# A depthwise convolution on TensorE: four fp32 column tiles fed by shifted copies, in a two-block transformer kernel

## The chip, the cores and the metric

The kernel is one program on one core of a Trainium2 chip. The metric is the time of an execution on the device in microseconds, the median of three runs. A profiled execution of the same program, taken apart from those runs, gives the trace from which all rows below come; its times are microseconds from the start of its span.

## What is computed

The program runs two blocks on 256 latent tokens and 256 context tokens of 1024 features, in fp32. The first is a two-layer transformer block (retention, then differential attention, each with a SwiGLU network). The second has a convolution layer and an mLSTM layer, each with a squared-ReLU network. Both blocks modulate each layer's input by shifts, scales and gates that are products of a conditioning vector with `ada_w`, one set for the latent stream and one for the context stream. The part around the change, cut from the reference:

```python
def adaln(cvec, w, b):
    return jnp.split(jax.nn.silu(cvec) @ w + b, 6, axis=-1)

def conformer_conv(u, rows, w_pw1, b_pw1, w_dw, b_dw, ln_g, ln_b, w_pw2, b_pw2):
    a = u @ w_pw1 + b_pw1
    a = a[..., :CONV_DIM] * jax.nn.sigmoid(a[..., CONV_DIM:])
    a = dwconv(a..., w_dw)            # 31 taps per feature; latent rows of 64 apart, context as one row
    a = jax.nn.silu(layer_norm(a + b_dw, ln_g, ln_b))
    return a @ w_pw2 + b_pw2

gates = jnp.concatenate([q, k, v], axis=-1) @ w_gate + b_gate    # mLSTM, 16 columns
```

The last layers need the context stream only in part: the second layer of the first block reads only shift and scale of the context's modulation, and in the last layer of the second block the context passes through shift 1 and scale 1 alone.

## The kernel before, in words

The instructions of each engine are written out by hand in the order in which the engine runs them, with semaphores between engines; `w_lo_done`, `tile_done` and the like count finished steps. Names of engines in the trace: PE is TensorE, DVE VectorE, ACT ScalarE, POOL GpSimd, SP the queue that issues most DMAs.

**Products.** All large matrices are cut into 620 weight tiles of 128x1024, loaded by SP into a ring of four slots (`load_phase`, L575). ScalarE makes the high part of a tile (`hi`, L1787), VectorE the rest of it (`lo`, L2527), three tiles ahead of TensorE (`hi_ahead`, `lo_ahead`). An fp32 product is done as three products of fp32r parts, high by high, low by high and high by low (`split_mm`, L782, its three lines L784 to L786). Plain fp32 products, which show as two records each in the trace, are used for sums over features with a matrix of ones, for the gates and for score products.

**The convolution's stage.** The phase `pw1` has 16 tiles; tiles 2p and 2p+1 give the value and the gate of feature chunk p, 128 features by 512 tokens, p from 0 to 7. ScalarE takes the sigmoid of the gate, VectorE multiplies it in and writes the padded chunk `conv_in` (`conv_input`, L3231), in a ring of three slots. Each of the 31 taps is one shifted reading of that chunk times one number per feature. They are divided over three engines: TensorE does the last `PE_TAPS[p]` taps (14 in chunk 0, 10 in chunks 1 to 6, 15 in chunk 7) as products with 128x128 diagonal matrices, in split form (`conv_taps`, L1323); ScalarE does taps 0 and 1; VectorE the others, one `scalar_tensor_tensor` each (L3272), then adds TensorE's bank to its sum (`conv_z`, L3282). ScalarE writes the diagonal matrices tap by tap (`conv_diag`, L2204) and the chunk's high part, VectorE its low part (`conv_lo`, L3247). TensorE's order is pw1 tile 2, tile 3, taps of chunk 0, then tile 2p+2, taps of chunk p, feature sum of chunk p-2 (`conv_feature_sum`, L1339), tile 2p+3, and so on (loop at L1361); before the first and the last chunk it issues dummy products (`turn_over`, L806) that nothing reads. After the last feature sum come the layer norm and the phase `pw2`.

**Modulation.** VectorE multiplies each 128x1024 tile of `ada_w` with a row vector per stream and sums it (`ada_product`, L2548, `ada_tile`, L2556), two products a tile, in between its other work; `ada_finish` (L2564) adds the bias and 1 to the scales, `norm_gains` (L3310) folds them into a layer norm's gain and bias.

**Gates.** `gate_products` (L1521) forms the 16 gate columns as fp32 products whose outputs lie at partitions 0, 32, 64 and 96 of a bank, so that four of them stand in four column ranges of TensorE's array. For xc they come in eight places of the phase `ml_o` (`q_gates`, L1569), for k in two places after each of four quarters (`k_gates`, L1587). The same form, with 512 columns, stands at L1484 in the phase `up`.

Of the kernel before, what the change touches and what calls it, by code (L numbers as in the profile page):

```python
# [25 lines left out]
P = 128  # L26
D = 1024
# [12 lines left out]
PE_TAPS = [14] + [10] * 6 + [15]  # L40
ACT_TAPS = 2
PE_TAPS_MAX = max(PE_TAPS)
# [5 lines left out]
CONV_IN = CONV_ALL * CONV_PITCH  # L48
CONV_RING = 3
# [60 lines left out]
def _ada_at(n_tiles, n_ada, end):  # L110
# [15 lines left out]
SHARED = {"conv_w_hi_done": ("decay_exp", RET_HEADS),  # L126
# [52 lines left out]
          "xcl_back": ("diff_tab_in", 32),  # L179
# [15 lines left out]
def program(nc, weights, ada, c_rows_d, x_t, ctx2_t, vecs_d, consts_d, ret_rope_d, ret_decay_d, diff_tab_d, lam_d,  # L195
            b_o_d, w_gate_d, sel_d, ln_rows_d, out_d):
# [8 lines left out]
    with ctx:  # L205
# [108 lines left out]

        CIN = at("conv_in", [P, CONV_RING, CONV_IN], ARENA)
        CHI = at("conv_in_hi", [P, CONV_RING, CONV_IN], ARENA + 9 * K, F32R)
        CLO = at("conv_in_lo", [P, CONV_RING, CONV_IN], ARENA + 18 * K, F32R)
        CZ = at("conv_z", [P, 8, TOK], ARENA + 32 * K)
        CACC = at("conv_acc", [P, 4, TOK], ARENA + 48 * K)
        WDHI = at("conv_w_hi", [P, 8 * CONV_W], ARENA + 92 * K, F32R)  # L320
        WDLO = at("conv_w_lo", [P, 8 * CONV_W], ARENA + 93 * K)
        CDHI = at("conv_diag_hi", [P, 2, PE_TAPS_MAX, P], ARENA + 56 * K, F32R)
        CDLO = at("conv_diag_lo", [P, 2, PE_TAPS_MAX, P], ARENA + 72 * K, F32R)

        def conv_rows(T, p, first, n=GRID_W):

            return T[:, p % CONV_RING, :].rearrange("p (r w) -> p r w", w=CONV_PITCH)[:, :, first:first + n]

# [201 lines left out]
        def _(sp):  # L530
# [43 lines left out]

            def load_phase(ph, n_ada=0, g0=0, area=None, goes_on=False, at_tile=0):  # L575
# [65 lines left out]
            load_phase("pw1")  # L641
# [17 lines left out]
        def _(pool):  # L659
# [38 lines left out]
            pool.dma_start(X[:, :, LAT:TOK], ctx2_t).then_inc(S("x_in"), 16)  # L698

# [79 lines left out]
        def _(pe):  # L779
# [543 lines left out]
            def conv_taps(p):  # L1323

                if p >= 2:
                    pe.wait_ge(S("conv_z_done"), p - 1)
                if p in (0, DC - 1):
                    turn_over(6 if p == 0 else 4, conv_bank(p))
                pe.wait_ge(S("conv_diag_done"), p + 1)
                pe.wait_ge(S("cin_lo_done"), N("cin_lo_done", p + 1))  # L1330
                out = PS[conv_bank(p)][:, :].rearrange("p (r w) -> p r w", w=GRID_W)
                for j in range(PE_TAPS[p]):
                    first = CONV_W - PE_TAPS[p] + j
                    last = split_mm(out, (CDHI[:, p % 2, j, :], CDLO[:, p % 2, j, :]),
                                    (conv_rows(CHI, p, first), conv_rows(CLO, p, first)),
                                    j == 0, j == PE_TAPS[p] - 1)
                last.then_inc(S("conv_pe_done"), 1)
# [231 lines left out]
            def q_gates(k):  # L1569
# [17 lines left out]
            def k_gates(g, k):  # L1587
# [193 lines left out]
        def _(act):  # L1781
# [417 lines left out]
            f(WDHI[:, :], vec("w_dw", 0, 8 * CONV_W), ACT.Copy).then_inc(S("conv_w_hi_done"), 1)  # L2199
# [4 lines left out]
            def conv_diag(p):  # L2204

                if p >= 2:
# [1818 lines left out]
```

## Time and profile before

| | |
|---|---|
| median of three runs | 2981.17 us (2980.44 to 2983.12) |
| profiled execution | 2995.97 us, its span 2994.2 us |
| mean granted clock of TensorE in it | 0.999 |
| busy, share of the span | PE 99%, DVE 69%, ACT 39%, POOL 6% |
| chain that ended last | PE 89%, DVE 7%, ACT 2% |
| DMA | 478 MB moved, 160 GB/s on average |

Busy time counts instructions from their start to their modelled end; products overlap, so their pace is read from start to start. An engine's share says how full it is, not that it bounds the time; the chain of work that ended last says which engine's steps followed on each other up to the end.

### The profile page before, as it was taken

How to read it: one execution, taken by the hardware profiler on the slowest of the kernel's cores; microseconds unless marked ns; L12 is line 12 of the kernel's file. 1: busy time of each engine (PE TensorE's matmuls, PEld its weight loads, DVE VectorE, ACT ScalarE, POOL GpSimd, SP SyncE). 2: the span in 40 equal slices, each digit the busy share in tenths (PEclk: the TensorE clock that was granted, in tenths of full speed). 3: DMA queues.
4: the chain of work that ended last, by engine and by line, in shares of the span. 5: the costliest groups of instructions: out<-in, count | busy, mean ns of one | idle time of the engine just before them, and what ended most of it. 6: DMA issues, size and time to landing. Idle time of an engine off the chain costs nothing.

```text
span 2994.2 us, 40362 instructions
## 1 busy us (share of the span) xinstructions
PE 2954.5 (99%) x14459; PEld 2411.5 (81%) x14459; DVE 2079.7 (69%) x3248; ACT 1171.1 (39%) x1782; POOL 185.2 (6%) x160
## 2 busy tenths in 40 slices
PE   9999999999999999999999999999999999999998
PEld 7888678888887788977888888688877887876787
DVE  6973688877785788699898886456644622656875
ACT  3223434332144665555441323443243522323443
POOL 0300000000001000000030210000000000002120
PEclk9999999999999999999999999999999999999999
DMA  6672055756633156411266562673265622452554
GB/s 239 214 250 99 22 186 172 218 200 238 210 108 114 57 175 210 157 57 43 85 203 212 172 194 69 232 253 104 101 228 194 226 95 96 146 186 99 197 187 144
DMA packets 125092, 478.24 MB, mean 160 GB/s; under 512 B 13739, under 2 KB 13740, under 8 KB 122756
## 3 DMA queue, kind: packets, MB, share of 16 engines
q1 hardware_dynamic: 119092, 442.56, 44.2%
q0 software_dynamic: 5840, 33.51, 3.0%
q8 instruction: 105, 1.72, 0.2%
q14 instruction: 55, 0.44, 0.0%
HBM read 458.19 MB, written 17.83 MB: 159 GB/s over the span
## 4 chain that ended last, share of the span: by engine, by line
PE 89%; DVE 7%; ACT 2%; issue 1%; DMA 1%; SPq 0%; POOL 0%; DVEq 0%; ACTq 0%
PE bank L784 23%; PE bank L785 23%; PE bank L786 23%; PE bank L797 6%; PE bank L798 3%; PE bank L1715 2%; PE bank L1683 1%; PE bank L1095 1%; DVE w_lo L2530 1%; PE bank L796 1%; DVE x_res L2655 1%; ACT w_hi L1783 1%; PE bank L1042 1%; DVE x_res L2661 1%; PE bank L1201 1%
## 5 line engine op out<-in xcount | busy, mean ns | idle before, releaser
L2530 DVE TENSOR_TENSOR w_lo<-w_raw,w_hi 128x1024 fp32r<-128x1024 f32 x585 | 718.4, 1231 | 545.5 <-ACT w_hi L1783 536.6
L1783 ACT ACTIVATE w_hi<-w_raw 128x1024 fp32r<-128x1024 f32 x588 | 618.8, 1055 | 758.8 <-PE bank L786 631.0
L784 PE MATMUL bank<-h_hi,w_hi 128*128 128x512 f32 (+1 forms) x1432 | 525.7, 367 | 2.8 <-DVE h_lo L3305 1.0
L785 PE MATMUL bank<-h_lo,w_hi 128*128 128x512 f32 (+1 forms) x1432 | 518.3, 362 | 0.0
L786 PE MATMUL bank<-h_hi,w_lo 128*128 128x512 f32 (+1 forms) x1432 | 518.1, 362 | 0.0
L784 PEld LDWEIGHTS bank<-h_hi,w_hi 128*128 128x128 f32 x1432 | 270.3, 189 | 61.3 <-issue 15.8
L785 PEld LDWEIGHTS bank<-h_lo,w_hi 128*128 128x128 f32 x1432 | 270.4, 189 | 42.3 <-issue 1.2
L786 PEld LDWEIGHTS bank<-h_hi,w_lo 128*128 128x128 f32 x1432 | 270.3, 189 | 41.7
L784 PE MATMUL bank<-w_hi,xm_hi 128*128 128x512 f32 x512 | 202.3, 395 | 0.0
L786 PE MATMUL bank<-w_hi,xm_lo 128*128 128x512 f32 x512 | 199.6, 390 | 0.0
L785 PE MATMUL bank<-w_lo,xm_hi 128*128 128x512 f32 x512 | 199.3, 389 | 0.0
L797 PE MATMUL bank<-h_hi,w_hi 128*128 128x512 f32 x532 | 190.8, 398 | 2.6 <-DVE h_hi L3408 2.2
L798 PE MATMUL bank<-h_hi,w_lo 128*128 128x256 f32 x532 | 149.2, 280 | 0.0
L715 POOL TENSOR_TENSOR mlp_lo<-tmp,mlp_hi 128x512 f32 (+1 forms) x64 | 95.3, 1489 | 555.6 <-DVE tmp L3481 456.9
L784 PE MATMUL bank<-ffn_hi,w_hi 128*128 128x256 f32 (+1 forms) x360 | 120.0, 333 | 1.7 <-issue 1.7
L797 PEld LDWEIGHTS bank<-h_hi,w_hi 128*128 128x128 f32 x532 | 100.1, 188 | 24.5 <-issue 2.2
L786 PE MATMUL bank<-ffn_hi,w_lo 128*128 128x256 f32 (+1 forms) x360 | 119.7, 333 | 0.0
L785 PE MATMUL bank<-ffn_lo,w_hi 128*128 128x256 f32 (+1 forms) x360 | 119.7, 332 | 0.0
L784 PEld LDWEIGHTS bank<-w_hi,xm_hi 128*128 128x128 f32 x512 | 96.1, 188 | 24.1 <-issue 3.4
L784 PE MATMUL bank<-w_hi,h_hi 128*128 128x512 f32 x288 | 113.7, 395 | 1.6 <-DVE w_lo L2530 1.6
L786 PEld LDWEIGHTS bank<-w_hi,xm_lo 128*128 128x128 f32 x512 | 96.1, 188 | 20.5
L786 PE MATMUL bank<-w_hi,h_lo 128*128 128x512 f32 x288 | 112.2, 390 | 0.0
(451 smaller groups left out, 5615.9 us busy)
## 6 DMA issues: line engine op xcount, KB each, us to landing
w_raw<-in_weights SPq DMA_DIRECT2D x620, 512.0 KB, 4.1
ada_ring_f<-in_ada SPq DMA_DIRECT2D x56, 512.0 KB, 3.3
ada_ring_g<-in_ada SPq DMA_DIRECT2D x44, 512.0 KB, 3.3
ada_ring_b<-in_ada SPq DMA_DIRECT2D x38, 512.0 KB, 4.3
ada_ring_a<-in_ada SPq DMA_DIRECT2D x32, 512.0 KB, 3.7
ada_first<-in_ada SPq DMA_DIRECT2D x16, 512.0 KB, 15.3
v_spill<-ml_v POOLq DMA_DIRECT2D x4, 1024.0 KB, 6.5
o_spill<-ml_o_grp POOLq DMA_DIRECT2D x4, 1024.0 KB, 4.6
```

The lines of the kernel that those rows point to most:

```text
L715: pool.tensor_tensor(mlo[:, t, 0:T], tmp(s % 2, T), mhi[:, t, 0:T].bitcast(F32), SUB)\
L784: mm(out, lhs[0], rhs[0], start=start, stop=False)
L785: mm(out, lhs[0], rhs[1], start=False, stop=False)
L786: return mm(out, lhs[1], rhs[0], start=False, stop=stop)
L796: return mm(bank[:, :], lhs[0], row, start=False, stop=True)
L797: mm(bank[:, :], lhs[0], row, start=start, stop=False)
L798: return mm(cross, lhs[1], row[:, 0:LAT], start=False, stop=False)
L1042: last = mm(PS[7][:, 2 * n:2 * n + 2], ADA_RAW[:, n, k * P:(k + 1) * P], vec("c_cols", 2 * k, 2), start=k == 0, stop=k == DC - 1)
L1095: last = mm(PS[3 + t][:, :], ATT[:, a, i0:i0 + P], RV[:, v, 512 * h:512 * (h + 1)], start=n == 0, stop=n == len(keys) - 1)
L1715: last = mm(PS[6 + n % 2][:, :], MPT(h, d)[:, j, t * P:(t + 1) * P], MV2[:, j, 512 * h:512 * (h + 1)], start=i == 0, stop=i == len(keys) - 1)
L1783: return nc.scalar.activation(out, in_, func, **kw)
L2530: V.tensor_tensor(WLO[:, slot, :], RAW[:, slot, :], WHI[:, slot, :].bitcast(F32), SUB)\
```

## The change

Three parts.

**The convolution.** TensorE's taps come in sets of four neighbouring taps: 4 sets (16 taps) in chunks 0 to 6 and 8 sets (31 taps and a zero) in chunk 7. For each group i of 32 features, SP copies the group from `conv_in` to the four partition ranges of `conv_shifted`, shifted by 0 to 3 columns: sixteen DMAs of 32x752 a chunk (`conv_shifts`), put in SP's order behind weight loads. One product then has 128 rows, four shifts by 32 features, and 32 output columns, in plain fp32; the four groups go to partitions 0, 32, 64 and 96 of the bank. The weights `conv_sets` are made by eight VectorE products at the stage's start, from a table that POOL loads earlier. Gone are the diagonal matrices, and high and low parts of the chunk. In chunks 0 to 6 ScalarE does two taps and VectorE 13; in chunk 7 both do none. TensorE takes chunk p after tile 2p+3 instead of after 2p+2, and chunks 5 and 6 together after tile 15. VectorE adds TensorE's bank one chunk later than before.

**Modulation.** Products of the context stream that nothing reads are left out: in the first 32 tiles of `ffn0_in`, the 16 of `mlp0b_in` and the 8 of `mlp0b_out`; `ada_finish` and `norm_gains` are cut to what is used.

**Gates.** All eight groups of xc are issued at one place, and both groups of k after each quarter at one place.

```diff
-PE_TAPS = [14] + [10] * 6 + [15]
+CONV_SHIFTS = 4
+PE_SETS = [4] * 7 + [8]
...
+            def conv_shifts(p):
+                slot = p % CONV_RING
+                sp.wait_ge(S("pw1_a_free"), p + 1)
+                if p >= CONV_RING:
+                    sp.wait_ge(S("conv_pe_done"), p - CONV_RING + 1)
+                for i in range(4):
+                    for j in range(CONV_SHIFTS):
+                        sp.dma_start(CSHIFT[32 * j:32 * j + 32, slot, i, :], CIN[32 * i:32 * i + 32, slot, j:j + CONV_IN])\
+                            .then_inc(S(f"conv_shifted{slot}"), 16)
...
-            load_phase("pw1")
+            first = FIRST["pw1"] + SLOTS + LOOKAHEAD
+            for t in range(COUNT["pw1"]):
+                if t % 2 == 0 and t:
+                    conv_shifts(t // 2 - 1)
+                sp.wait_ge(S("w_lo_done"), first + t + 1 - SLOTS)
+                sp.dma_start(RAW[:, (first + t) % SLOTS, :], weights[first + t]).then_inc(raw_full[(first + t) % SLOTS], 16)
+            conv_shifts(DC - 1)
...
+            pool.dma_start(CTAB[:, :], conv_tab_d).then_inc(S("conv_tab_in"), 16)
...
                 if p in (0, DC - 1):
                     turn_over(6 if p == 0 else 4, conv_bank(p))
-                pe.wait_ge(S("conv_diag_done"), p + 1)
-                pe.wait_ge(S("cin_lo_done"), N("cin_lo_done", p + 1))
-                out = PS[conv_bank(p)][:, :].rearrange("p (r w) -> p r w", w=GRID_W)
-                for j in range(PE_TAPS[p]):
-                    first = CONV_W - PE_TAPS[p] + j
-                    last = split_mm(out, (CDHI[:, p % 2, j, :], CDLO[:, p % 2, j, :]),
-                                    (conv_rows(CHI, p, first), conv_rows(CLO, p, first)),
-                                    j == 0, j == PE_TAPS[p] - 1)
+                pe.wait_ge(S("conv_sets_done"), N("conv_sets_done", p + 1))
+                shifted = f"conv_shifted{p % CONV_RING}"
+                pe.wait_ge(S(shifted), N(shifted, 256 * (p // CONV_RING + 1)))
+                for n in range(PE_SETS[p]):
+                    for i in range(4):
+                        out = PS[conv_bank(p)][32 * i:32 * i + 32, :].rearrange("p (r w) -> p r w", w=GRID_W)
+                        last = mm(out, CSETS[:, 4 * p + n, i, :], conv_rows(CSHIFT[:, :, i, :], p, CONV_SHIFTS * n),
+                                  start=n == 0, stop=n == PE_SETS[p] - 1)
...
             for t in range(2, 16):
                 pw1_tile(t)
-                if t == 3:
-                    conv_taps(0)
-                if t % 2 == 0 and t >= 4:
+                if t % 2 and t < 13:
                     conv_taps(t // 2 - 1)
-                    if t >= 6:
-                        conv_feature_sum(t // 2 - 3)
+                elif t >= 6 and t % 2 == 0:
+                    conv_feature_sum(t // 2 - 3)
+            conv_taps(DC - 3)
+            conv_taps(DC - 2)
             conv_feature_sum(DC - 3)
             conv_taps(DC - 1)
...
-                if 4 <= k < 12:
-                    f = 2 * (k - 4)
-                    gate_products(2, (f, f + 1), 1, lambda n: XC[:, n, :], f == 0, f == MLC - 2)
+                    for f in range(0, MLC, 2):
+                        gate_products(2, (f, f + 1), 1, lambda n: XC[:, n, :], f == 0, f == MLC - 2)
...
-                if k in (3, 4):
-                    o = 4 * g + 2 * (k - 3)
-                    gate_products(1, (o, o + 1), 4 * (g % 2) + 1, lambda f: MK[:, f, :], k == 3, k == 4)
+                    for o in (0, 2):
+                        gate_products(1, (4 * g + o, 4 * g + o + 1), 4 * (g % 2) + 1, lambda f: MK[:, f, :], o == 0, o == 2)
...
-            def ada_product(a, tile, area):
+            def ada_product(a, tile, area, used=(0, 1)):
                 junk, _, rows = area
-                for st in range(2):
+                for st in used:
...
-                    ada_tile(t, i, s, 8, 48 + t0, AREA_G)
+                    ada_tile(t, i, s, 8, 48 + t0, AREA_G, (0, 1) if t0 else (0,))
...
+            for p in range(DC):
+                n = 4 * PE_SETS[p]
+                V.tensor_tensor(CSETS[:, 4 * p:4 * p + PE_SETS[p], :, :].rearrange("p n i c -> p (n i) c"),
+                                CTAB[:, 0:32].unsqueeze(1).broadcast_to([P, n, 32]),
+                                CTAB[:, 32 + 32 * p:32 + 32 * p + n].unsqueeze(2).broadcast_to([P, n, 32]), MUL)\
+                    .then_inc(S("conv_sets_done"), 1)
...
-                conv_lo(p)
-                for j in range(ACT_TAPS, CONV_W - PE_TAPS[p]):
+                if p == DC - 1:
+                    lo_ahead("pw1", t, t)
+                    for n in range(DC - 3, DC):
+                        conv_z(n)
+                    break
+                first = CONV_SHIFTS * PE_SETS[p] + ACT_TAPS
+                for n, j in enumerate(range(first, CONV_W)):
...
+                if 0 < p < DC - 2:
+                    conv_z(p - 1)
...
-                        ada_tile(t, i, s, 8, 120 + 32 * n, AREA_F)
+                        ada_tile(t, i, s, 8, 120 + 32 * n, AREA_F, (0,) if n else (0, 1))
...
-                            ada_tile(t, i, s, SLOTS, 168, AREA_F)
+                            ada_tile(t, i, s, SLOTS, 168, AREA_F, (0,))
```

Two places where the order of instructions changes. First VectorE: in the program before, one chunk of the convolution (here chunk 2) stands as follows.

```order
L3237 SCALAR_TENSOR_TENSOR conv_in<-bank,vecs,tmp 128x8x64
L3238 SCALAR_TENSOR_TENSOR conv_in<-bank,vecs,tmp 128x3x15
L3241 SCALAR_TENSOR_TENSOR conv_in<-bank,vecs,tmp 128x3x15
L2530 TENSOR_TENSOR w_lo<-w_raw,w_hi 128x1024 x2
L3250 TENSOR_TENSOR conv_in_lo<-conv_in,conv_in_hi 128x752
L3272 SCALAR_TENSOR_TENSOR conv_acc<-conv_in,vecs,conv_acc 128x512 x19
L3278 TENSOR_TENSOR conv_acc<-conv_acc 128x512
L3282 TENSOR_TENSOR conv_z<-conv_acc,bank 128x512
```

In the changed program the same place, with the stage's start ahead of it (line numbers are those of the changed program):

```order
L2527 TENSOR_TENSOR w_lo<-w_raw,w_hi 128x1024 x2
L3247 TENSOR_TENSOR conv_sets<-conv_tab 128x512 x7
L3247 TENSOR_TENSOR conv_sets<-conv_tab 128x1024
L3232 SCALAR_TENSOR_TENSOR conv_in<-bank,vecs,tmp 128x8x64
L3233 SCALAR_TENSOR_TENSOR conv_in<-bank,vecs,tmp 128x3x15
L3236 SCALAR_TENSOR_TENSOR conv_in<-bank,vecs,tmp 128x3x15
L3284 SCALAR_TENSOR_TENSOR conv_acc<-conv_in,vecs,conv_acc 128x512 x13
L3290 TENSOR_TENSOR conv_acc<-conv_acc 128x512
```

The conv_sets products stand ahead of the first conv_in; a chunk has 13 taps instead of 19 and no low part, and its conv_z comes one chunk later.

Second TensorE, at the end of the stage. Before, behind tile 15:

```order
L1342 MATMUL bank<-conv_z,ones 128x512
L809 MATMUL bank<-vecs,ones 128x256 x4
L784 MATMUL bank<-conv_in_hi,conv_diag_hi 128x512
L785 MATMUL bank<-conv_in_lo,conv_diag_hi 128x512
L786 MATMUL bank<-conv_in_hi,conv_diag_lo 128x512
```

In the changed program behind tile 15 (L1352 are the sets, L1359 the feature sums, L826 the dummy products):

```order
L1352 MATMUL bank<-conv_shifted,conv_sets 32x512 x32
L1359 MATMUL bank<-conv_z,ones 128x512
L826 MATMUL bank<-vecs,ones 128x256 x4
L1352 MATMUL bank<-conv_shifted,conv_sets 32x512 x32
L1359 MATMUL bank<-conv_z,ones 128x512
L826 MATMUL bank<-vecs,ones 128x256 x3
L1359 MATMUL bank<-conv_z,ones 128x512
```

Chunks 5 and 6 (32 products together) moved behind tile 15, ahead of the feature sum of chunk 5; chunk 7 has 32 products where it had 45.

## Rows read from the trace of the kernel before

**Rows 1.** the page: busy time, and the chain that ended last
```profile
PE 2954.5 (99%) x14459; PEld 2411.5 (81%) x14459; DVE 2079.7 (69%) x3248; ACT 1171.1 (39%) x1782; POOL 185.2 (6%) x160
...
PE 89%; DVE 7%; ACT 2%; issue 1%; DMA 1%; SPq 0%; POOL 0%; DVEq 0%; ACTq 0%
```

**Rows 2.** windows: us, busy us of each engine, clock, DMA share, GB/s
```profile
1252.86:1263.75 10.89, 10.89 (x51) 9.00 (x49) 1.06 (x1) 9.76 (x27) 0.00 (x0) 1.00 0.15 48
1263.75:1407.79 144.04, 142.68 (x599) 111.94 (x597) 137.81 (x206) 80.97 (x198) 0.00 (x0) 1.00 0.17 55
```

**Rows 3.** TensorE's timeline (start us, us, instruction, idle before), the first chunk
```profile
1263.75 2.75 PE L809 MATMUL bank<-vecs,ones 128*128 128x256 f32 x12
1266.97 0.47 PE L784 MATMUL bank<-conv_in_hi,conv_diag_hi 128*128 128x512 f32 x1 [0.47 <-DVE conv_in_lo L3250]
...
1277.04 0.39 PE L784 MATMUL bank<-h_hi,w_hi 128*128 128x512 f32 x1
```

**Rows 4.** TensorE's timeline, the last chunk and the feature sums
```profile
1404.78 1.02 PE L1342 MATMUL bank<-conv_z,ones 128*128 128x512 f32 x2
...
1406.93 1.02 PE L1342 MATMUL bank<-conv_z,ones 128*128 128x512 f32 x2
1407.79 1.46 PE L809 MATMUL bank<-vecs,ones 128*128 128x256 f32 x6
```

**Rows 5.** VectorE's timeline, one chunk
```profile
1278.20 0.74 DVE L3237 SCALAR_TENSOR_TENSOR conv_in<-bank,vecs,tmp 128x512 f32<-128x512 f32 x1
...
1279.32 2.36 DVE L2530 TENSOR_TENSOR w_lo<-w_raw,w_hi 128x1024 fp32r<-128x1024 f32 x2
...
1282.45 12.68 DVE L3272 SCALAR_TENSOR_TENSOR conv_acc<-conv_in,vecs,conv_acc 128x512 f32<-128x512 f32 x19
...
1296.57 0.74 DVE L3237 SCALAR_TENSOR_TENSOR conv_in<-bank,vecs,tmp 128x512 f32<-128x512 f32 x1
```

**Rows 6.** TensorE's timeline, one gate group of 512 columns, and its weight loads
```profile
1876.93 0.39 PE L786 MATMUL bank<-h_hi,w_lo 128*128 128x512 f32 x1
1877.24 1.05 PE L1484 MATMUL bank<-w_full,x_res 128*16 128x512 f32 x8
...
1878.56 0.39 PE L785 MATMUL bank<-h_lo,w_hi 128*128 128x512 f32 x1
...
1877.24 0.13 PEld L1484 LDWEIGHTS bank<-w_full,x_res 128*16 128x16 f32 x8 [0.35 <-issue]
```

**Rows 7.** ScalarE's timeline, table load, sigmoid and weight part
```profile
1259.72 1.28 ACT L1783 ACT_TABLE_LOAD   x1
1261.02 0.69 ACT L1783 ACTIVATE tmp<-bank,vecs 128x512 f32<-128x512 f32 x1
1261.60 1.05 ACT L1783 ACTIVATE w_hi<-w_raw 128x1024 fp32r<-128x1024 f32 x1
```

**Rows 8.** SP's issues (start us, us, count), and the DMA view's stores
```profile
15.78 5.83 SPq L539 DMA_DIRECT2D w_raw<-in_weights  x4
...
66.31 1.28 SPq L601 DMA_DIRECT2D w_raw<-in_weights  x3
...
out_t<-z_tok SPq DMA_DIRECT2D x4, 256.0 KB, 2.1
```

**Rows 9.** windows and TensorE's timeline around the wait at 2585
```profile
2585.00:2590.00 5.00, 2.98 (x11) 2.27 (x10) 4.77 (x7) 3.72 (x4) 0.00 (x0) 0.73 0.29 84
...
2587.42 0.80 PE L797 MATMUL bank<-xm_hi,w_hi 128*128 128x512 f32 x1 [2.02 <-DVE w_lo L2530]
...
2588.22 0.63 PE L797 MATMUL bank<-xm_hi,w_hi 128*128 128x512 f32 x1
...
2590.77 0.39 PE L797 MATMUL bank<-xm_hi,w_hi 128*128 128x512 f32 x1
```

**Rows 10.** a window with unread products, and their group on VectorE
```profile
560.00:720.00 160.00, 160.00 (x707) 132.49 (x706) 126.73 (x184) 53.64 (x65) 0.00 (x0) 1.00 0.62 204
...
L2552 DVE SCALAR_TENSOR_TENSOR ada_junk_g<-ada_ring_g,ada_rows_g 128x1024 f32<-128x1024 f32 x31 | 37.8, 1218 | 0.6 <-DMA ada_ring_g<-in_ada 0.6
```

More of the change, by code:

```diff
@@ L48 @@
 CONV_IN = CONV_ALL * CONV_PITCH
+CONV_SPAN = CONV_IN + CONV_SHIFTS
 CONV_RING = 3
@@ L2198, in _ @@
             weights_only("diff_out")
-            f(WDHI[:, :], vec("w_dw", 0, 8 * CONV_W), ACT.Copy).then_inc(S("conv_w_hi_done"), 1)
             ffn(1, LAT, 3, 3, 16)
             h_hi(4, LAT, shifts(2, 0))
-            def conv_diag(p):
-                if p >= 2:
-                    act.wait_ge(S("conv_pe_done"), p - 1)
-                for j in range(PE_TAPS[p]):
-                    tap = p * CONV_W + CONV_W - PE_TAPS[p] + j
-                    f(CDHI[:, p % 2, j, :], IDENT[:, :], ACT.Copy, scale=vec("w_dw", tap))
-                    last = f(CDLO[:, p % 2, j, :], IDENT[:, :], ACT.Copy, scale=WDLO[:, tap:tap + 1])
-                last.then_inc(S("conv_diag_done"), 1)
-            act.wait_ge(S("conv_w_lo_done"), N("conv_w_lo_done", 1))
             for t in range(16):
@@ L2217, in _ @@
                 hi_ahead("pw1", t, t)
-                if t == 0:
-                    conv_diag(0)
                 if t % 2 == 0:
@@ L2589, in early_ada @@
                             dve.wait_ge(S("ada_used"), g0 + n_ada)
-                            ada_finish(a0, a1)
+                            ada_finish(*finish)
             def last_weight(ph):
@@ L3308, in _, with norm_gains @@
                     lo_ahead("pw2", 0, 0)
-            def norm_gains(g, b, j, layer, first):
+            def norm_gains(g, b, j, layer, first, used=(0, 1)):
                 a = layer * 2 * ADA_TILES
@@ L3316, in norm_gains @@
                 a_gain, a_bias = FUSE[:, 4 * DC:5 * DC], FUSE[:, 5 * DC:6 * DC]
-                for st in range(2):
+                for st in used:
                     V.tensor_tensor(f_gain[:, st::2], sc[:, st::2], gain, MUL)
@@ L3322, in norm_gains @@
                 own(V.tensor_scalar(a_bias, bias, ALPHA, None, MUL))
-                own(V.tensor_tensor(f_bias, f_bias, sh, ADD))
+                for st in used:
+                    own(V.tensor_tensor(f_bias[:, st::2], f_bias[:, st::2], sh[:, st::2], ADD))
             lo_ahead("pw2", 1, 1)
@@ L3834, in _ @@
                 if t == 5:
-                    norm_gains("ln1_g", "ln1_b", 1, 3, 3)
+                    norm_gains("ln1_g", "ln1_b", 1, 3, 3, (0,))
                 if t == 9:
@@ L4011 @@
     w_gate = a["ml_w_gate_2"][0].reshape(3, MLC, P, 16).transpose(2, 0, 1, 3).reshape(P, 3, 256)
+    taps = np.concatenate([a["conv_w_dw_2"][0], np.zeros((1, D), f32)], axis=0)
+    taps = taps.reshape(8, CONV_SHIFTS, DC, 4, 32).transpose(1, 4, 2, 0, 3).reshape(P, -1)
+    conv_tab = np.concatenate([np.tile(np.eye(32, dtype=f32), (4, 1)), taps], axis=1)
     arrays = {"weights": weights, "ada": ada, "c_rows": c_rows, "x_t": x_t, "ctx2_t": ctx2_t, "vecs": vecs, "consts": consts,
               "ret_rope": ret_rope, "ret_decay": ret_decay, "diff_tab": diff_tab, "lam": lam, "b_o": b_o,
-              "w_gate": w_gate, "sel": sel, "ln_rows": ln_rows}
+              "w_gate": w_gate, "sel": sel, "ln_rows": ln_rows, "conv_tab": conv_tab}
     arrays = {k: np.ascontiguousarray(v) for k, v in arrays.items()}
```

92 lines of the change are left out of this document (42 added, 50 removed).

## The prediction

> **What bounds the kernel now.** I began with the shares of the page and the chain that ended last: TensorE is busy for 99% of the span and carries 89% of the chain [rows 1]. So a change is worth what it takes off TensorE's queue, less what TensorE then waits for; VectorE (69%) and ScalarE (39%) count only where TensorE waits for them. Second come the windows: the convolution's stage, from the last product of pw1 tile 3 (1263.75) to the last feature sum (1407.79), is 144.0 us, at a granted clock of 1.00, with VectorE busy for 137.8 of them [rows 2]. Third, TensorE's timeline there. Two pw1 tiles are 48 products in 10.89 us, 0.227 each [rows 2]; the first chunk's 42 tap products take 10.07 us, 0.24 each [rows 3]; the only wait of note at the start is 0.47 us behind 2.75 us of dummy products [rows 3], and the last chunk ends the stage [rows 4]. Last, VectorE's own line: one chunk is 18.4 us from conv_in to conv_in (1278.20 to 1296.57), 12.7 of them 19 taps at 0.667 [rows 5]. Both engines are full at the same pace, and the change takes work from both.
>
> **The price of four column tiles.** The kernel already does such products, in the gates. One group is four fp32 products of 16 columns each, into four partition ranges of one bank. The last plain product before it starts at 1876.93 (so its slot ends at 1877.16), and the second after it at 1878.56 (so the first should have had 1878.33): the group costs 1.17 us [rows 6]. A whole fp32 product of 512 columns holds TensorE for 0.86 us (1406.93 to 1407.79) [rows 4], so the four run side by side and 0.31 us is the change to tiles and back. No row shows two sets in a row, so a set inside a train lies between 0.86 (change paid once per train) and 1.17 us (paid by every set); nothing gives less than 0.86, which is the two passes of one fp32 product. I take 0.86: the group's eight weight loads lie within 0.13 us of its start [rows 6], those of the second pass under the first, and the next set's can lie so too.
> The Trainium skill (TensorE: Matmul & The Clock Gate, section "Measured speedup vs the span model") gives 3.07 times for four tiles in rows and 2.38 for three in columns, not four times. By 3.07 a set would be an estimated 1.12 us and the forecast below 9.4 us later; the row's 1.17 with the change inside is 2.9 times, without it four.
>
> **What goes from TensorE.** 89 taps of three products give way to 36 sets of four (4 in seven chunks, 8 in the last). Sum from 1263.75 on, in the new order:
> - The copies of chunk 0. VectorE now does the low part of weight tile 4, then eight conv_sets products, then conv_in(0). Tiles 0 and 1 end at 1252.86. ScalarE then loads its table (1.28), does the sigmoid (0.6) and the high part of weight tile 4 (1.0) [rows 7], VectorE its low part in some 1.15 [rows 5]: about 1257. Seven 128x512 products at 0.6 and one of 1024 at 1.15 are 5.4 us (the nearest VectorE rows [rows 5]): 1262.5; conv_in 1.1: 1263.6. Sixteen copies then leave SP's queue one by one. Three issues without a wait took 1.28 us, 0.43 each [rows 8], so the last leaves 6.45 us after the first. Landing: 2.1 us, as the 256 KB stores [rows 8]. Ready: 1272.2, so TensorE stands from 1266.5 (the end of the dummies) to 1272.2.
> - Chunk 0: 4 x 0.86 + 0.31 = 3.75. After TensorE had stood for 2.02 us at 2585 the granted clock fell to the lower of its two levels, 1.2 GHz (mean 0.73 in that window); from 2587.42 to 2590.77, 3.35 us, the products ran at half pace, some 1.6 us lost [rows 9]. I add 1.6: 1277.55.
> - Twelve tiles (4 to 15), 65.3; chunks 1 to 4, 15.0; feature sums 0 to 4, 4.3. Tile 15 ends at 1362.15. Chunks 5 and 6 in one train, 7.2, and sum 5: 1370.2.
> - Chunk 7. Tile 13 ended at 1350.4; VectorE does conv_in 1.1, two weights 2.3, 13 taps 8.7 and an addition 0.7 for chunk 6: 1363.2; conv_in(7) 1.1, two weights 2.3; SP one load 0.4, then 6.45 and 2.1: copies at 1375.6, some 3.6 us after the four dummies. Eight sets 7.2, clock 0.8 (half the price): 1383.6; the last two sums with their dummies 3.0 [rows 4]: 1386.6.
> The stage shortens by 1407.8 - 1386.6 = **21.2 us**.
> In between nothing waits: a period on TensorE is 10.9 + 3.75 + 0.86 = 15.5 us, on VectorE 1.1 + 2.3 + 8.7 + 0.7 + 0.6 = 13.4. Copies of chunk p land 1.1 + 2.3 + 0.4 + 6.45 + 2.1 = 12.3 us after tile 2p+1, and TensorE wants them at 15.5. Behind them on SP stand weight loads that wait for VectorE's next chunk anyway. Copies from SBUF to SBUF are not in the trace.
>
> **Gates.** The w_gate products of xc go from eight groups to one, those of k from eight to four: 11 changes less at 0.31 [rows 6], **3.4 us** (0 if every set pays).
> **Unread products.** 56 VectorE products (32 + 16 + 8) at 1.22 us go, 68 us of VectorE. In a window of 160 us that holds 31 of them TensorE is busy for all 160, at full clock [rows 10]: TensorE waits for none of them, so 0. The few more small operations of ada_finish and norm_gains lie beside the same tiles.
> **ScalarE** loses its 178 conv_diag copies, off the path after the start: 0. The new table's load stands on POOL's queue in the attention phase, long before its use: 0.
>
> **Sum:** 21.2 + 3.4 = 24.6 us. The profiled execution took 2995.97 us (span 2994.2), 14.8 above the median of the three runs, 2981.17; I take the difference off the median: **2956.6 us**. A measurement of this kernel can tell 0.2%, 6 us. Its own range: with copies 0.1 us cheaper each (3 us at both ends together) and no clock lost 2951; with copies 0.12 us dearer and the clock lost in full twice 2961.
>
> **Rivals.**
> 1. Every set pays the change. For: no row has a train. Against: the background loads above. 29 sets more than trains in the stage at 0.31 is 9.0, and the gates' 3.4 goes: **2969**. Chance 0.13. The rule of the skill on 3.07 times would end near it.
> 2. Slower: the copies bound the stage. Each reads 32 partitions and writes 32 others; none of the kind is in the trace. With x us per copy, chunk p is ready 5.9 + 15x after tile 2p+1, and TensorE's period is 10.7 + 7.5x once that passes 15.5, so from x = 0.64. Chunks 0 and 7 lose 15 (x - 0.43) each, five periods 7.5 (x - 0.64) each; the gain is gone at x = 0.91. At the start of the program, with the queues full, SP's issues are 1.1 us apart, four in 5.83 us, the first longer [rows 8]: x = 1.12 loses 38.7 us, **2995**. Against: those carry 512 KB each, these 96 KB, and the weight loads leave the DMA engines idle for 83% of the stage [rows 2]. Chance 0.06.
> 3. The tiles run one after another, so the change does not do what it says: 36 sets at 3.44 cost 93 us more: **3049**. The gate group speaks against it. Chance 0.02.
>
> **How the numbers follow.** The forecast has 0.76; 0.03 are left for mixtures of rivals 1 and 2 that end near 2980. The forecast's own range and rival 1 hold 0.89; 2950 to 2971 takes in both and should hold the time 8 times in 10. Faster: 0.76 + 0.13 and a part of the mixtures, 0.90; within 0.2%: the rest of them, 0.02; slower: rivals 2 and 3, 0.08.
>
> **What would show it.** Right: 36 groups of eight conv_shifted records, some 0.86 us from one to the next; a wait of 5 to 7 us at chunk 0 and of 3 to 4 at chunk 7, behind the copies; a granted clock below 1 after the first; chunks about 15.5 us apart; one train of xc gates of some 3.7 us. Wrong: copies landing over 10 us after their first issue in every chunk, waits before chunks 1 to 6, or 1.1 us per set.

## The result, and the profile after

In 20 executions of each kernel the changed one took 2974.26 us in the median (2966.58 to 2980.28) and the one before 2989.3 (2980.44 to 2996.8): a ratio of 0.995, 95% interval 0.9937 to 0.9964, so 0.5% faster. To read these numbers one needs to know that each kernel's times fall into two groups of 10, a short and a long start: with the short one before takes 2982.9 and after 2968.1 in the median, with the long one 2995.6 and 2979.5. The 13 us lie in the first 55 us of the program, where the 16 `first_sq` products take 0.59 us each in the trace of after (short) and 1.06 in that of before (long):

```profile
L1038 PE MATMUL bank<-first_sq,ones x16: 1061/1061/1201, 18.8 to 41.9; 128*128 128x512 f32 x16
...
L1055 PE MATMUL bank<-first_sq,ones x16: 592/592/1190, 18.6 to 31.9; 128*128 128x512 f32 x16
```

The trace records the full clock of TensorE for the first time at 54.6 us in before and at 21.5 us in after; in all thirteen traces of this case it is either 53.9 to 55.2 us, with products of 1.06 us, or 21.5 to 22.8, with products of 0.59. What decides between the two stays open. The three runs shown for before were short ones; its profiled execution was a long one.

So with like starts the change is worth 14.8 us (short) or 16.1 (long), where 24.6 were forecast, and the range, 2950 to 2971, misses the median.

The page of after: busy time, and the chain that ended last (for [rows 1]).

```profile
PE 2910.1 (98%) x14480; PEld 2363.8 (80%) x14480; DVE 1977.1 (67%) x3088; ACT 1113.0 (38%) x1593; POOL 178.5 (6%) x161
...
PE 78%; issue 10%; DVE 7%; ACT 2%; DMA 2%; SPq 1%; POOL 0%; DVEq 0%; ACTq 0%; POOLq 0%
```

Windows of after (us, then busy us of each engine, clock, DMA share, GB/s): the stage, two pw1 tiles in it (for [rows 2]), then the stretches around the two waits of TensorE (for [rows 9]).

```profile
1250.37:1381.44 131.07, 115.37 (x619) 71.40 (x618) 94.19 (x141) 28.98 (x36) 0.00 (x0) 0.95 0.60 150
1265.76:1276.90 11.14, 11.14 (x52) 8.93 (x48) 6.92 (x11) 1.64 (x2) 0.00 (x0) 1.00 0.68 164
1254.00:1258.00 4.00, 0.00 (x0) 0.00 (x0) 4.00 (x7) 0.00 (x0) 0.00 (x0) 0.89 0.65 154
1258.00:1262.00 4.00, 1.48 (x8) 0.45 (x12) 3.83 (x7) 1.68 (x3) 0.00 (x0) 0.50 0.31 74
...
1366.00:1370.00 4.00, 0.44 (x4) 0.23 (x8) 0.00 (x0) 0.00 (x0) 0.00 (x0) 0.54 0.55 130
1370.00:1374.00 4.00, 4.00 (x28) 1.11 (x24) 0.00 (x0) 0.00 (x0) 0.00 (x0) 0.61 0.02 4
```

The stage takes 131.07 us in place of 144.04: 13.0 less, where the forecast had 21.2. VectorE fell from 137.8 to 94.2 busy us; TensorE now stands for 15.7 of the 131 us, and at the end of both waits its clock is at the lower of its two levels (0.50 and a mean of 0.54; 0.5 is 1.2 GHz). TensorE's timeline of after shows the two places: chunk 0 behind tile 3 (for [rows 3]), and chunk 7 with the last sums (for [rows 4]); the last line is all its waits for the copies (us in total, times, longest).

```profile
1250.37 2.75 PE L826 MATMUL bank<-vecs,ones 128*128 128x256 f32 x12
1260.52 5.31 PE L1352 MATMUL bank<-conv_shifted,conv_sets 128*32 128x512 f32 x32 [7.40 <-DMA conv_shifted<-conv_in]
1265.76 0.50 PE L801 MATMUL bank<-h_hi,w_hi 128*128 128x512 f32 x1
...
1361.06 1.89 PE L826 MATMUL bank<-vecs,ones 128*128 128x256 f32 x8
1369.56 8.83 PE L1352 MATMUL bank<-conv_shifted,conv_sets 128*32 128x512 f32 x64 [6.61 <-DMA conv_shifted<-conv_in]
1378.32 1.12 PE L1359 MATMUL bank<-conv_z,ones 128*128 128x512 f32 x2
...
1380.58 1.02 PE L1359 MATMUL bank<-conv_z,ones 128*128 128x512 f32 x2
1381.44 0.81 PE L826 MATMUL bank<-vecs,ones 128*128 128x256 f32 x3
...
PE bank L1352 <- DMA conv_shifted<-conv_in: 15.7, 5, 7.4
```

The other three waits are 0.39, 0.91 and 0.38 us, before chunks 2, 4 and 6.

SP's timeline of after around chunk 0 and chunk 7 (for [rows 8]), and the DMA view's line (queue, count, KB each, median us from issue to landing):

```profile
1248.73 10.11 SPq L582 DMA_DIRECT2D conv_shifted<-conv_in  x16
...
1356.15 1.47 SPq L656 DMA_DIRECT2D w_raw<-in_weights  x2
1357.72 10.06 SPq L582 DMA_DIRECT2D conv_shifted<-conv_in  x16
...
conv_shifted<-conv_in SPq DMA_DIRECT2D x128, 94.0 KB, 3.4
```

Sixteen issues take 10.1 us, 0.63 from start to start (forecast 0.43), and from the first issue to TensorE's first product are 11.8 us (forecast 8.55). The last copy of chunks 0 and 7 lands 2.1 and 2.3 us after its issue starts, near the forecast's 2.1, so the issues make the difference. The two weight loads ahead of chunk 7's copies wait for VectorE, so the copies start 2.9 us after conv_in(7) ends at 1354.9.

Elsewhere the traces, aligned by the same products, agree with the forecast. The gates take 3.8 us less: from the last gate product of v to the product with `gate_sel` behind all gates (L1633) 371.7 us before, 367.9 after (forecast 3.4). Their train of eight groups:

```profile
2221.74 3.65 PE L1543 MATMUL bank<-ml_xc,x_res 128*16 128x256 f32 x64
```

From the first product with a weight tile as its left side to the last `ffn` product are 1099.9 us before and 1099.3 after, so the unread products gave at most 0.6 (forecast 0). One loss is new: TensorE waits 1.2 us for the reload of `ml_v` at 2637. All eleven traces with the new convolution have this wait, of 0.6 to 1.5 us, and neither of the two without it has; why the reload lands later there stays open.

Below, a run's stage is given as above, 131.07 for the changed kernel, from one trace of each run. Where the order of the tiles differs it is counted from the last `ffn` product, which starts 22.55 us ahead of tile 3's end in both kernels.

### The profile page after: what moved, and what is told of

The parts are those of the page before. It is cut to its first block, busy times and chain, and to the rows that moved or that the text cites. A ratio compares the mean times of both kernels' runs of the same rounds, so it can differ in the third digit from the quotient of the medians.

```text
span 2964.8 us, 40076 instructions
## 1 busy us (share of the span) xinstructions
PE 2910.1 (98%) x14480; PEld 2363.8 (80%) x14480; DVE 1977.1 (67%) x3088; ACT 1113.0 (38%) x1593; POOL 178.5 (6%) x161
## 4 chain that ended last, share of the span: by engine, by line
PE 78%; issue 10%; DVE 7%; ACT 2%; DMA 2%; SPq 1%; POOL 0%; DVEq 0%; ACTq 0%; POOLq 0%
PE bank L801 21%; PE bank L803 20%; PE bank L802 20%; PE bank L814 4%; PE bank L815 2%; PE bank L1730 2%; SPq L582 1%; DVE w_lo L2527 1%; PE bank L1112 1%; PE bank L1352 1%; DVE x_res L2653 1%; PE bank L813 1%; DVE x_res L2659 1%; PE bank L1218 1%; PE bank L1501 1%
## 5 line engine op out<-in xcount | busy, mean ns | idle before, releaser
L732 POOL TENSOR_TENSOR mlp_lo<-tmp,mlp_hi 128x512 f32 (+1 forms) x64 | 88.1, 1377 | 543.8 <-DVE tmp L3492 442.1
```

What stands on the lines that cost most here:

```text
L732: pool.tensor_tensor(mlo[:, t, 0:T], tmp(s % 2, T), mhi[:, t, 0:T].bitcast(F32), SUB)\
```

## The experiments

**Without the convolution's part.** Before, with the two small parts of the change:

```diff
-                if 4 <= k < 12:
-                    f = 2 * (k - 4)
-                    gate_products(2, (f, f + 1), ...)
+                    for f in range(0, MLC, 2):
+                        gate_products(2, (f, f + 1), ...)
...
-                    ada_tile(t, i, s, 8, 48 + t0, AREA_G)
+                    ada_tile(t, i, s, 8, 48 + t0, AREA_G, (0, 1) if t0 else (0,))
```

> The kernel before with two of the change's three parts: the unread modulation products left out and the gate products in fewer groups; the convolution is as it was. Theory (the forecast's sum): the stage from tile 3's end to the last feature sum stays at 144.0 us, the products save nothing (the landmarks from the first h_hi product to the gates keep their distances within 0.3 us), the gates save 3.4 us; so 3.4 us in all, beside whichever start of the program the run has. Rival: the vector engine's freed time moves the context stages too, and the landmarks drift by more than 1 us before the gates.

The stage is 144.04 us, the gates 367.9 in place of 371.7, and from the first product with a weight tile as its left side to the last gate products of v 2067.7 in place of 2068.3. The small parts are worth 3.8 and at most 0.6 us, near the 3.4 and 0 of the forecast; the convolution alone has to explain the stage.

**Fewer, larger copies.** Each source row is read at four shifts by one DMA, and the rows of the weights are put in the order in which the shifted rows now lie:

```diff
-                    for j in range(CONV_SHIFTS):
-                        sp.dma_start(CSHIFT[32 * j:32 * j + 32, slot, i, :], CIN[32 * i:32 * i + 32, slot, j:j + CONV_IN])\
-                            .then_inc(S(f"conv_shifted{slot}"), 16)
+                    src = CIN[32 * i:32 * i + 32, slot, 0:CONV_IN]
+                    part, last = src.ap[0], src.ap[-1]
+                    src = bass.AP(src.tensor, src.offset, [list(part), [1, CONV_SHIFTS], list(last)])
+                    sp.dma_start(CSHIFT[:, slot, i, :], src).then_inc(S(f"conv_shifted{slot}"), 16)
...
```

> The changed kernel with 4 copies a chunk in place of 16: one for each group of 32 features, which reads each source row at four shifts and writes 128 partitions (the rows of a set are interleaved to match: partition 4c+j in place of 32j+c); same bytes, same products. Theory 1 (SP's price for an issue, 0.63 us from start to start, is what makes the copies late): the issue of a chunk falls from 10.1 to about 2.5 us, chunk 0's wait from 7.4 to under 1 us and chunk 7's from 6.7 to about 0; with the copies early the clock keeps its upper level at chunk 7, and the stage falls from 131.1 to between 112 and 116 us. Rival (the bytes or the rows are the price, 1.5 MB a chunk in 10 us): four issues take 2.5 us each, or the landing comes 8 us later than the issue; the stage stays within 2 us of 131.

Theory 1, as it stood, fell: the stage is 128.0 us, not 112 to 116. The rival, within 2 us of 131, did not come either. SP's timeline of this run at chunk 0, its windows there, and TensorE's waits in the stage (us in total, times, longest):

```profile
1248.98 5.78 SPq L584 DMA_DIRECT2D conv_shifted<-conv_in  x4
...
1250.00:1252.00 2.00, 2.00 (x11) 1.73 (x10) 2.00 (x4) 2.00 (x4) 0.00 (x0) 1.00 0.84 93
1252.00:1254.00 2.00, 1.38 (x7) 0.87 (x5) 2.00 (x4) 0.90 (x1) 0.00 (x0) 1.00 0.95 190
1254.00:1256.00 2.00, 0.00 (x0) 0.00 (x0) 2.00 (x4) 0.00 (x0) 0.00 (x0) 1.00 0.89 262
1256.00:1258.00 2.00, 0.00 (x0) 0.00 (x0) 2.00 (x4) 0.00 (x0) 0.00 (x0) 0.80 0.89 196
...
PE bank L1353 <- DMA conv_shifted<-conv_in: 12.6, 3, 6.6
```

The first two issues of a chunk take 0.6 us each, with four times the bytes; the next two are held for 2.5 and 1.9. The DMA engines are now busy for 0.84 to 0.95 of the time (0.62 to 0.68 with 16 copies), and from first issue to first product are 10.3 us in place of 11.8. So the issue was the longest limit, and the transfers of 1.5 MB stand 1.5 us behind it. The short waits of the middle chunks are gone but for one of 0.16 us. At chunk 7 the copies land 2.6 us sooner in the stage, TensorE comes as much sooner, and the wait stays at 6.6.

**Two queues.** Groups 2 and 3 are issued by ScalarE:

```diff
-                for i in range(4):
+                for i in range(2):
                     for j in range(CONV_SHIFTS):
                         sp.dma_start(...)
...
+                    for i in range(2, 4):
+                        for j in range(CONV_SHIFTS):
+                            act.dma_start(CSHIFT[32 * j:32 * j + 32, slot, i, :], ...)
```

> The changed kernel with the same 16 copies a chunk, 8 issued by SP and 8 by ScalarE. Theory 1 (price of an issue on one queue): both issue side by side, the last leaves 5 us after the first, chunk 0's wait falls from 7.4 to about 2.4 us and chunk 7's from 6.7 to about 1.6; ScalarE has room for 5 us more a chunk (about 4.2 of 15.5 us used); the stage falls from 131.1 to 118 to 122 us. Rival (transfers share what limits them): the issues of both queues slow to 1.2 us, the waits stay, the stage stays within 2 us of 131.

Both were wrong about the whole: the stage is 145.4 us, longer than before the change. At chunk 0 the two queues do issue side by side (about 0.6 us each) and from the first issue to the first product are 8.9 us, with the DMA engines full. A window of chunk 0, then ScalarE's and VectorE's timelines at chunk 1:

```profile
1252.00:1254.00 2.00, 0.72 (x4) 0.29 (x2) 0.00 (x0) 0.25 (x1) 0.00 (x0) 1.00 1.07 223
...
1265.33 5.03 ACTq L2234 DMA_DIRECT2D conv_shifted<-conv_in  x8
1270.40 1.44 ACT L1798 ACTIVATE conv_acc<-conv_in,vecs 128x512 f32<-128x512 f32 x2 [12.75 <-issue]
...
1271.25 8.70 DVE L3292 SCALAR_TENSOR_TENSOR conv_acc<-conv_in,vecs,conv_acc 128x512 f32<-128x512 f32 x13 [3.56 <-ACT conv_acc L1798]
```

ScalarE issues for 5 us ahead of its two taps, and VectorE's sums start from those: VectorE stands for 3.6 us in this chunk, and chunks 2 to 4 follow each other in 17.3 us where the changed kernel needs 15.6 to 16.6. The Trainium skill (Trainium Kernel Development and Optimization, section "Key Constraints") says that all queues share the 16 DMA engines, so that a second one saves issue time alone. The trace agrees at chunk 0: 8.9 us with full DMA engines, not half of 11.8.

**Sets in turn.**

```diff
+            conv_set(0)
...
                 conv_input(p)
+                if p + 1 < DC:
+                    conv_set(p + 1)
```

> The changed kernel with the column sets built by VectorE one chunk ahead (chunk 0's before its input, chunk p+1's behind the input of chunk p) in place of all eight ahead of conv_in(0). Theory 3 (the eight sets, 5.43 us, hold conv_in(0) and with it chunk 0's copies): conv_in(0) comes 4.7 us earlier, chunk 0's wait falls from 7.4 to about 2.7 us, the stage from 131.1 to 124.5 to 126.5 us, and chunk 7 is as late as before. Theory 1 alone gives the same at chunk 0 and says that 6.7 us stay at chunk 7. Rival: conv_in(0) is held by ScalarE's gate, and nothing moves (131).

Chunk 0's wait is 2.65 us, its train 3.6 at full clock in place of 5.3, and tile 4 starts 6.4 us sooner. But the stage is 127.4, not the 124.5 to 126.5 expected: 2.7 us of it were given back. Chunk 0's train, and TensorE's waits in the stage:

```profile
1255.97 3.64 PE L1352 MATMUL bank<-conv_shifted,conv_sets 128*32 128x512 f32 x32 [2.65 <-DMA conv_shifted<-conv_in]
...
PE bank L1352 <- DMA conv_shifted<-conv_in: 12.8, 6, 6.6
```

The short ones now stand at chunks 1, 3, 4 and 6, 0.5 to 1.5 us each: coming sooner than before, TensorE meets the pace of the copies. The forecast had put that bound at 0.64 us a copy; 0.63 is measured.

**Copies ahead of the loads on SP.**

```diff
+                if t == 2:
+                    conv_shifts(0)
                 if t % 2 == 0 and t:
-                    conv_shifts(t // 2 - 1)
+                    conv_shifts(t // 2)
...
-            conv_shifts(DC - 1)
```

> The changed kernel with chunk p's 16 copies placed on SP ahead of the two weight loads that they stood behind (for chunks 1 to 7; those loads wait for VectorE's w_lo, which follows conv_in(p)). Theory 4 (the loads' wait holds the copies back by 3.0 us in every chunk, and the first four-copy run lost its gain at chunk 7 to this and to transfers): the copies start 0.3 us after conv_in(p) in place of 3.0, chunk 7's wait falls from 6.6 to about 3.7 us, the waits of 0.4 and 0.9 us at chunks 2 and 4 go, chunk 0 keeps its 7.4 us; the stage falls from 131.1 to between 124.5 and 127.5 us. The weights land 10 us later, ahead of their use still. Rival (SP's order costs nothing, the copies are held by transfers): 131 within 1 us; or the late weights stall ScalarE's w_hi, and the stage is above 131.

The stage is 127.2 us, within what was expected. TensorE's waits in it:

```profile
PE bank L1353 <- DMA conv_shifted<-conv_in: 11.7, 2, 7.4
```

The middle waits are gone and chunk 7's is 4.3 us, of 6.6; 3.7 were expected.

**One pair of tiles later.**

```diff
-                if t % 2 and t < 13:
-                    conv_taps(t // 2 - 1)
+                if t % 2 and 3 < t < 15:
+                    conv_taps(t // 2 - 2)
...
-                    turn_over(6 if p == 0 else 4, conv_bank(p))
+                    turn_over(0 if p == 0 else 4, conv_bank(p))
```

> The changed kernel with the products of chunk p one pair of tiles later on TensorE (chunk 0 behind tile 5, chunk 4 behind tile 13) and without the six dummy products at chunk 0; copies as they were. Theory (only where the products stand makes chunk 0 wait; the copies are ready 22 us after conv_in(0) at the latest): chunk 0's wait of 7.4 us, its dummies of 2.75 us and the 1.7 us of lower clock go, chunks 1 to 6 wait for nothing, chunk 7 keeps its 6.6 us; the stage (counted from tile 3's end) falls from 131.1 to 117.5 to 120 us. Rival (VectorE's sum of chunk p-1, now later, holds up conv_in(p+1) and so the tiles): waits of tiles for conv_in appear, stage above 122.

It fell short: 127.3 us, in the rival's range, and VectorE holds the tiles up, though not by the way that the rival named. TensorE's waits in the stage:

```profile
PE bank L1352 <- DMA conv_shifted<-conv_in: 7.4, 2, 6.6
PE bank L801 <- DVE w_lo L2527: 5.6, 1, 5.6
```

With chunk 0's wait for the copies gone TensorE meets VectorE, which is late with the weights of tile 5: ahead of them stand 5.4 us of sets and 8.7 us of chunk 0's sums. The wait at chunk 0 had hidden a second one.

**Half copies.**

```diff
+                        for n in (0, CONV_IN // 2):
-                            sp.dma_start(CSHIFT[32 * j:32 * j + 32, slot, i, :], ...)
+                            sp.dma_start(CSHIFT[32 * j:32 * j + 32, slot, i, n:n + CONV_IN // 2], ...)
```

> The changed kernel with each copy cut into two halves of 376 columns: 32 issues a chunk, the same bytes. If an issue on SP costs 0.63 us from start to start whatever it moves, a chunk's issue takes 20 us, longer than TensorE's 15.6 us for a chunk, the copies set the period of the stage, and the stage grows to between 165 and 185 us. If the price goes by bytes, an issue takes 0.32 us, and the stage stays within 3 us of 131.

The stage is 186.8 us, a little over the 165 to 185 that the price per issue gave and far from the 131 of the price by bytes. SP at chunk 0:

```profile
1248.47 20.26 SPq L583 DMA_DIRECT2D conv_shifted<-conv_in  x32
```

32 issues of half the bytes, 0.63 each: the price of an issue does not go by bytes.

**All mended.** Four copies, sets in turn, copies first and one pair later together, with chunk 7's copies on two queues and no dummy products at chunk 0 (of the edit only what is not shown above):

```diff
-                    turn_over(6 if p == 0 else 4, conv_bank(p))
+                    turn_over(0 if p == 0 else 4, conv_bank(p))
...
+                elif p == DC - 1:
...
+                    for i in range(2, 4):
...
+                        act.dma_start(CSHIFT[:, p % CONV_RING, i, :], src).then_inc(S(f"conv_shifted{p % CONV_RING}"), 16)
```

> The changed kernel with all of it: four copies a chunk, sets built one chunk ahead, copies ahead of the weight loads, chunk 7's copies half on SP and half on ScalarE, products one pair of tiles later, no dummies at chunk 0. Theory (the wait at chunk 0, the wait at chunk 7 and the clock that falls in them are all that is left over in the stage): nothing waits before chunk 7, chunk 7 waits between 0 and 3 us behind its four dummies, the stage falls from 131.1 to between 109 and 113 us, 18 to 22 us below the changed kernel's, and the time by as much, to 2945 to 2950 us where the program starts as in the shorter of its two ways. Rival (VectorE's 13.4 us a chunk and its sums become the bound): the stage stays above 116.

117.5 us: above the 109 to 113 expected, and above 116 as the rival had it. TensorE's two waits, then VectorE and SP at the end:

```profile
PE bank L1354 <- DMA conv_shifted<-conv_in: 5.2, 1, 5.2
PE bank L803 <- DVE w_lo L2537: 1.4, 1, 1.4
...
1347.50 8.70 DVE L3297 SCALAR_TENSOR_TENSOR conv_acc<-conv_in,vecs,conv_acc 128x512 f32<-128x512 f32 x13
1356.30 0.69 DVE L3303 TENSOR_TENSOR conv_acc<-conv_acc 128x512 f32<-128x512 f32 x1
1357.02 0.75 DVE L3242 SCALAR_TENSOR_TENSOR conv_in<-bank,vecs,tmp 128x512 f32<-128x512 f32 x1
...
1358.15 1.21 SPq L584 DMA_DIRECT2D conv_shifted<-conv_in  x2
1359.73 5.77 SPq L659 DMA_DIRECT2D w_raw<-in_weights  x2
```

Tile 15 ends at 1354.2, yet conv_in(7) starts 2.8 us later, behind chunk 6's sums; and two weight loads of 512 KB go out amid the copies, which land 11.0 us after their first issue.

**The clock alone.**

```diff
-                    turn_over(6 if p == 0 else 4, conv_bank(p))
+                    turn_over(22 if p == 0 else 18, conv_bank(p))
```

> The changed kernel with 22 dummy products ahead of chunk 0 in place of 6 and 18 ahead of chunk 7 in place of 4 (0.46 us each, as long as the two waits of 7.4 and 6.6 us). Theory (a part of what the waits cost is the clock that falls in them, 1.7 us of products at half rate at chunk 0 and 1.5 at chunk 7): the waits for the copies go to under 0.5 us each without the copies coming sooner, the granted clock stays at its upper level, chunk 0's train takes 3.6 us in place of 5.3 and chunk 7's about 7.2 in place of 8.8; the stage falls from 131.1 to 127.5 to 128.5 us. Rival (the longer trains are the first reads of fresh copies, not the clock): 131 within 0.5 us.

As expected: 128.4 us, and the copies take no less: 11.65 us from first issue to landing at chunk 0, as in the changed kernel, and 12.6 at chunk 7 in place of 11.7. TensorE's trains of chunk 0 and chunk 7, and the windows around them:

```profile
1273.14 3.64 PE L1352 MATMUL bank<-conv_shifted,conv_sets 128*32 128x512 f32 x32 [0.49 <-DMA conv_shifted<-conv_in]
1276.71 0.50 PE L801 MATMUL bank<-h_hi,w_hi 128*128 128x512 f32 x1
...
1381.24 7.08 PE L1352 MATMUL bank<-conv_shifted,conv_sets 128*32 128x512 f32 x64 [1.42 <-DMA conv_shifted<-conv_in]
1388.24 1.13 PE L1359 MATMUL bank<-conv_z,ones 128*128 128x512 f32 x2
...
1263.00:1277.00 14.00, 13.51 (x78) 9.57 (x77) 13.83 (x22) 4.67 (x6) 0.00 (x0) 1.00 0.55 141
1371.00:1390.00 19.00, 17.58 (x108) 10.64 (x109) 1.44 (x2) 0.00 (x0) 0.00 (x0) 1.00 0.37 93
```

At a granted clock of 1.00 four sets take 3.57 us and eight 7.00, start to start; in the changed kernel 5.24 and 8.76. The clock in the waits cost 1.7 and 1.8 us of products; 2.7 of these 3.5 us reach the stage's end, since chunk 7's copies land only 1.0 us sooner in it.

**TensorE's order kept.** Copies, sets and SP's order together, the last two loads held back:

```diff
+                if t == COUNT["pw1"] - 2:
+                    slot = (DC - 1) % CONV_RING
+                    sp.wait_ge(S(f"conv_shifted{slot}"), N(f"conv_shifted{slot}", 64 * ((DC - 1) // CONV_RING + 1)))
```

> The changed kernel with four copies a chunk, sets built one chunk ahead, copies ahead of the weight loads, and the last two weight loads held until chunk 7's copies have landed; TensorE's order as in the changed kernel. Theory (each of the bounds stands just behind the one before it, so that single edits gave 3 to 4 us and together they give nearly their sum): chunk 0's copies start 4.5 us sooner and take 10 us in place of 11.8, its wait is 1 to 2 us and the clock stays up; chunk 7's wait falls from 6.6 to between 2 and 3.5 us; the stage falls from 131.1 to between 116 and 120 us. Rival (the single edits' gains overlap): the stage stays above 125.

119.3 us, 11.8 below the changed kernel, where the three edits alone gave 3.1, 3.7 and 3.8: the gains add, with the loads held back besides. TensorE's waits in the stage:

```profile
PE bank L1357 <- DMA conv_shifted<-conv_in: 5.0, 2, 4.0
```

Chunk 0 waits 1.0 us; chunk 7 still 4.0, more than was expected.

**VectorE's order too.** The version with all mended, the last two loads held back as in the run before, and:

```diff
+                    if p == 0 and n == 5:
+                        lo_ahead("pw1", 2, 2)
+                    if p == DC - 2 and n == 9:
+                        dve.wait_ge(S("tile_done"), FIRST["pw1"] + 16)
+                        dve.wait_ge(S("pw1_gate_free"), DC)
+                        conv_input(DC - 1)
```

> The version with all of it (products one pair of tiles later, no dummies at chunk 0), and VectorE and SP reordered at the two waits that it still had: the low part of the weights of tile 5 amid chunk 0's sums, chunk 7's input amid chunk 6's sums in place of behind them, and the last two weight loads held until chunk 7's copies have landed. Theory (what was left there is VectorE's order, 1.4 us at tile 5 and 2.8 at conv_in(7), and the loads' share of the DMA engines, some 3 us): tile 5 waits for nothing, conv_in(7) follows tile 15 by 1.3 us, its copies land within 9 us, chunk 7 waits under 1.5 us; the stage ends 6 to 9 us sooner than in the version before, 18 to 22 us sooner than in the changed kernel, counted from the same landmark (the last ffn product); time about 2946 us where the start is the short one. Rival (the copies are held by transfers that no order shortens): chunk 7 still waits over 4 us.

The stage is 109.9 us, 7.6 below the version with all mended and 21.1 below the changed kernel. VectorE's input of chunk 7, and TensorE at the end:

```profile
1352.51 0.75 DVE L3245 SCALAR_TENSOR_TENSOR conv_in<-bank,vecs,tmp 128x512 f32<-128x512 f32 x1 [0.78 <-DVE conv_acc L3307]
...
1361.18 1.89 PE L831 MATMUL bank<-vecs,ones 128*128 128x256 f32 x8
1363.00 7.08 PE L1357 MATMUL bank<-conv_shifted,conv_sets 128*32 128x512 f32 x64
1370.00 1.13 PE L1364 MATMUL bank<-conv_z,ones 128*128 128x512 f32 x2
```

Chunk 7's products wait for nothing, and its copies land 8.9 us after their first issue, in place of 11.0 in that version. The new order and the held loads were not tried apart. The time of this run, six executions, is 0.9867 of before's (0.9838 to 0.9895); from 2943.99 to 2961.62 us, all six lie below every execution of both kernels.

## Why the prediction was right or wrong

**Right.** TensorE's queue was the bound, and the change is faster. Column tiles run side by side with the change paid once per train: four sets were put at 3.75 us and take 3.57. So rival 1 is out: eight sets in 7.00 us are 0.875 each, where four products one by one would take 3.44, so they are 3.9 times as fast. The estimate of 1.12 us a set by the 3.07 times of the Trainium skill (TensorE: Matmul & The Clock Gate, section "Measured speedup vs the span model") does not hold for these trains; the measurement decides. The gates (3.4 forecast, 3.8 measured), the unread products (0 forecast, at most 0.6 measured), the place of both waits, and the clock's loss at chunk 0 (1.6 forecast, 1.7 measured) hold; ScalarE's part, put at nothing, was not tried alone.

**Wrong: the price of a copy.** The step was "three issues without a wait took 1.28 us, 0.43 each ..., so the last leaves 6.45 us after the first" [rows 8]. Those were loads of 512 KB from device memory; these copies take some 0.63 each, whatever they move (94 KB, 47 KB, or the first two of 376 KB). Together with the landing a chunk's copies take 11.8 us in place of 8.55. The prediction's own sign of being wrong came with it: in every chunk the copies land 11.6 to 12.4 us after their first issue. The stage is 8.2 us longer than forecast, counted from tile 3's end in both:

- chunk 0's train ends 1.59 us late: the copies take 3.24 longer, but start 1.54 sooner than summed, and the train is 0.11 shorter;
- tile 15 ends another 2.05 late: 1.30 of waits before chunks 2 and 4, where the forecast had none, since 0.63 lies at its own bound of 0.64; 1.47 in the tiles and sums, as two pw1 tiles take 11.14 us there and not 10.89; less 0.72 for four cheaper trains;
- the start of chunk 7's copies adds 0.41, the copies 3.29;
- the last train and sums 0.88, all of it the clock, charged there at half price.

The price of a copy makes some 6.5 of the 8.2: the mechanism was rival 2's, in the place that the forecast named, at a size between the two. By rival 2's own formula 0.63 costs 3.0 us at each end and nothing between. The clock's half price and the tiles, 0.9 and 1.5 us, are terms of the sum that were too small.

**Wrong: what a saved issue would give.** Theory 1, formed on the result, took SP's price for all of it. The runs show limits one behind another: issue (11.8 us a chunk), transfers (10.3 from one queue, 8.9 from two), the loads that the copies stand behind (2.9), the eight sets (4.8 at chunk 0), VectorE's sums (5.6 at tile 5, 2.8 at chunk 7). Single edits won 2.7 to 3.8 us where they helped, and two made it worse; the last version, with four of them, two queues at chunk 7 and VectorE's order, won 21.1.

**Wrong: the level.** The forecast took the profiled execution's extra 14.8 us off as scatter. It was the long start, which 10 of the 20 executions have, so the median of three, 2981.17, lies 8.1 us below that of 20. Of the 17.7 us between 2956.6 and 2974.26 this is nearly half, and the smaller gain is the rest; with the short start alone after takes 2968.1, inside the range, and the gain would still be 14.8 in place of 24.6.

## What to carry to other kernels

Price a DMA issue from a row of its own kind, and multiply by the count: many small copies from one memory to itself cost by the issue, 0.6 us here, and a product fed by them waits for the last. Where a chain of engines is tuned, take the next limit behind the one you lift from the same trace, because a single edit wins only the distance to it. Behind a wait of several us look for the slower clock: it cost 1.7 and 1.8 us of products at two places here, and dummy products through the whole wait gave 2.7 us of it back.

## What was not expected of the hardware

- An issue of a copy within on-chip memory took mostly 0.59 us on SP and 0.61 on ScalarE, the same for 47 and 94 KB, and 0.55 to 0.68 for the first two of 376 KB; a weight load of 512 KB right beside them took 0.33.
- In the run with four copies the third and fourth copy of 376 KB of each chunk held SP for 1.1 to 3.2 us each.
- Within the waits of 7.4 and 6.6 us the granted clock fell, at 1257.1 and 1366.3, and stayed at its lower level into the products behind them, until 1263.9 and 1373.2. After 2.65 us (the run with sets in turn) it did not fall; after 2.02 us at 2585 in the kernel before it did [rows 9]. So from these rows the length of a wait alone does not tell.
